# Feature-major inputs and outputs in an eight-core decoder trunk, with weights and sample values waited for slot by slot

**Trace summary.** How to read it: one execution, slowest core, us unless ns; L and a number is a source line. 1 busy time by engine, 2 the same in 40 slices (tenths; PEclk the granted TensorE clock), 3 DMA queues, 4 the chain that set the end, 5 groups by cost and what they waited for, 6 DMA issues and landing times.

```text
span 3817.2 us, 50938 instructions; the slowest of 8 cores (3750.1 to 3817.2 us)
## 1 busy us (share of the span) xinstructions
PE 3189.2 (84%) x17848; PEld 1570.1 (41%) x17848; DVE 1671.7 (44%) x3610; ACT 917.9 (24%) x1590; POOL 276.6 (7%) x349
## 2 busy tenths in 40 slices
PE   5499999787798989968778999887878999896894
PEld 4364444334343434433346444332433444343332
DVE  2442355363443434443635246527343434443453
ACT  2321020332222112123223102143132202213312
POOL 1000000011000000000100000002100000000110
PEclk8578899878799999978788999986979999997886
DMA  7322223177222322333861323409603132322652
GB/s 155 68 29 28 30 33 48 32 123 111 37 34 34 39 28 28 40 57 58 125 117 19 39 35 38 63 6 166 98 12 39 23 45 24 43 34 35 98 80 89
DMA packets 258176, 213.79 MB, mean 56 GB/s; under 512 B 6772, under 2 KB 216972, under 8 KB 257770
## 3 DMA queue, kind: packets, MB, share of 16 engines
q0 software_dynamic: 244992, 173.04, 33.7%
q1 hardware_dynamic: 12938, 37.50, 3.0%
HBM read 366.00 MB, written 19.62 MB: 101 GB/s over the span
## 4 chain that ended last, share of the span: by engine, by line
PE 72%; DMA 12%; DVE 7%; ACT 5%; issue 4%; DVEq 0%; SPq 0%; ACTq 0%; POOLq 0%; POOL 0%
PE PSA L214 61%; DMA TT<-ck 6%; PE PSA L372 3%; PE PSA L240 3%; DVE TB L1068 3%; ACT TB L581 3%; DMA WB<-w_in_c 2%; DVE TT L951 2%; PE PSA L307 1%; DMA WB<-w_o 1%; DMA TT<-xp 1%; ACT RS L585 1%; PE PSA L317 1%; DMA WB<-w_v 1%; DVE TT L1124 1%
## 5 line engine op out<-in xcount | busy, mean ns | idle before, releaser
L214 PE MATMUL PSA<-H,WB 128*128 128x512 bf16 (+1 forms) x8704 | 1671.3, 353 | 105.7 <-DMA WB<-w_in_c 97.1
L214 PEld LDWEIGHTS PSA<-H,WB 128*128 128x128 bf16 x8704 | 758.4, 100 | 1013.2 <-issue 276.3
L214 PE MATMUL PSA<-YA,WB 128*128 128x512 bf16 (+1 forms) x3840 | 706.4, 344 | 8.9 <-DVE YA L1092 5.5
L214 PEld LDWEIGHTS PSA<-YA,WB 128*128 128x128 bf16 x3840 | 326.2, 99 | 389.6 <-issue 62.3
L1068 DVE SCALAR_TENSOR_TENSOR TB<-TT,PSA 128x256 bf16<-128x256 bf16 x512 | 215.6, 421 | 345.3 <-PE PSA L511 241.5
L593 ACT ACTIVATE YA<-PSA 128x512 bf16<-128x512 f32 (+1 forms) x368 | 193.2, 546 | 491.6 <-PE PSA L214 491.3
L820 DVE TENSOR_TENSOR XP<-PSA,XP 128x512 f32<-128x512 f32 (+1 forms) x320 | 182.0, 586 | 274.2 <-PE PSA L214 274.1
L1011 DVE TENSOR_TENSOR TT<-PSA,TT 128x512 f32<-128x512 f32 (+1 forms) x160 | 91.2, 587 | 473.2 <-PE PSA L214 473.2
L593 ACT ACTIVATE TT<-PSA 128x512 f32<-128x512 f32 (+2 forms) x225 | 115.9, 538 | 737.3 <-PE PSA L214 611.1
L240 PE MATMUL PSA<-TB,onesb 128*128 128x256 bf16 (+1 forms) x576 | 116.8, 373 | 210.2 <-ACT TB L581 204.0
L809 DVE SCALAR_TENSOR_TENSOR H<-XP,GV,RS 128x256 bf16<-128x256 f32 (+1 forms) x576 | 217.7, 453 | 130.3 <-ACT RS L588 130.3
(11 more groups left out here) (155 smaller groups left out, 2268.6 us busy)
## 6 DMA issues: line engine op xcount, KB each, us to landing
TT<-ck POOLq DMA_DIRECT2D x64, 512.0 KB, 7.9
TT<-cv POOLq DMA_DIRECT2D x64, 512.0 KB, 8.7
WB<-w_in_c POOLq DMA_DIRECT2D x64, 512.0 KB, 6.0
WB<-w_in_ab POOLq DMA_DIRECT2D x40, 512.0 KB, 6.5
WB<-w_k POOLq DMA_DIRECT2D x16, 512.0 KB, 14.8
TT<-xp SPq DMA_DIRECT2D x8, 1024.0 KB, 10.0
WB<-w_v POOLq DMA_DIRECT2D x16, 512.0 KB, 9.9
WB<-w_out_ab POOLq DMA_DIRECT2D x16, 512.0 KB, 5.9
```

The lines of the kernel that those rows point to most:

```text
L214: mm = pe.matmul(PSA[:, b, 0:n], lhsT=wv[:, kc, col0:col0 + 128], rhs=src[:, kc, t0:t0 + n], start=(kc == 0), stop=(kc == nk - 1))
```

**Timings so far.**

- time, median of 3 runs: 3781.27 us (3758.73 to 3852.15)
- profiled execution: its own time, span of the slowest core: 3818.7 us, 3817.2 us
- spans of the 8 cores: 3750.1 to 3817.2 us
- busy: PE, DVE, ACT: 84%, 44%, 24%
- chain that ended last: PE 72%, DMA 12%, DVE 7%, ACT 5%, issue 4%
- DMA share in the first attention (783 to 883 us): 1.03 of 16 engines, 157 GB/s

**Task.**

```python
D_MODEL = 1024; BATCH = 8; SEQ = 2048; DEPTH = 4; DEC_BATCH = 128; N_MEM = 256; XA_HEADS = 4

def rms_norm(x, g):
    xf = x.astype(jnp.float32)
    y = xf * lax.rsqrt(jnp.mean(xf * xf, axis=-1, keepdims=True) + EPS)
    return (y * g.astype(jnp.float32)).astype(x.dtype)

def pool_sgu_mixer(h, pool_buf, pos0, w_in, pool_maps, pool_scale, sgu_w, sgu_b, sgu_g, w_out):
    z = h @ w_in                                   # xa, ga, u, v, gb of 1024 columns each
    ...
    pooled = causal_multi_pool(ext, L, pos0)       # windows 2, 4, 8, 16 over tokens
    ya = (pooled, per group, @ pool_maps) * pool_scale * jax.nn.silu(ga)
    vn = rms_norm(v, sgu_g)
    yb = u * chunk_spatial_mix(vn, sgu_w, sgu_b) * jax.nn.silu(gb)
    return jnp.concatenate([ya, yb], axis=-1) @ w_out, ext[:, -POOL_CTX:], vn

def short_conv_mixer(h, conv_buf, w_in, conv_w, w_out):
    z = h @ w_in                                   # bg, cg, xc, g of 2048 columns each
    ext = jnp.concatenate([conv_buf, cg * xc], axis=1)
    y = conv_w[0] * ext[:, 0:L] + conv_w[1] * ext[:, 1:L + 1] + conv_w[2] * ext[:, 2:L + 2]
    return (bg * y * jax.nn.silu(g)) @ w_out, ext[:, -CONV_CTX:]

def memory_kv(mem, g, w_k, w_v):
    mn = rms_norm(mem, g)
    return mn @ w_k, mn @ w_v                      # in heads

# for each of 4 layers: even = pool_sgu_mixer, odd = short_conv_mixer, then both groups cross-attend:
        kp, vp = memory_kv(mem_prompt, norm_mem_g[i], w_k[i], w_v[i])
        xp = xp + cross_attend(rms_norm(xp, norm_xattn_g[i]), kp, vp, w_q[i], w_o[i])
        xs = xs + cross_attend(rms_norm(xs, norm_xattn_g[i]), cache_mem_k[i], cache_mem_v[i], w_q[i], w_o[i])
# and at the end y = rms_norm(x, norm_final_g)
```

**Patch.** All inputs that used to be transposed on the chip arrive feature-major, prepared on the host: x (with the sample tokens behind the prompt), the memory tokens, both states, the gains as one table of 216 columns, and a transposed copy of the gating weights. y and the four new states leave feature-major too. The transposes and their evictions go. The memory tokens are loaded first and x behind them, straight into `XP`, one transfer for each block. The factor of the memory norm is worked out once, into `RSM`, with a ones matmul, and each layer multiplies it in with eight VectorE operations. The last norm writes into `XP`, which is stored block by block. In the odd layers a weight piece is waited for just before the projection that uses it. In attention the load of the values of sample s waits for the use of sample s - 2 rather than for a later matmul. The token blocks stay as they are.

```diff
-    xp_d = din("xp", [SEQ, D]); xs_d = din("xs", [NS, D]); mem_d = din("mem", [256, D])
-    spool_d = din("spool", [2, NS, 15, D]); sconv_d = din("sconv", [2, NS, 2, 2 * D])
+
+    x_d = din("x", [128, 8, NT]); mem_d = din("mem", [128, 8, 256])
+    spool_d = din("spool", [2, 128, 8, 15, NS]); sconv_d = din("sconv", [2, 128, 16, 2, NS])
+    gains_d = din("gains", [128, 216])
...
+    y_d = dout("y", [128, 8, NT])
+    npp_d = dout("npp", [2, 128, 8, 15]); nps_d = dout("nps", [2, 128, 8, 15, NS])
+    ncp_d = dout("ncp", [2, 128, 2, 16]); ncs_d = dout("ncs", [2, 128, 16, 2, NS])
...
-            for q8 in range(8):
-                xst = TT[:, q8 % 2, 0:2048].rearrange("p (a b) -> p a b", a=2)
-                pe.wait_ge(t_in[q8 % 2], T.val("t_in%d" % (q8 % 2), ("x", q8)))
...
+            def mem_norm():
+                pe.wait_ge(pool_s, T.val("pool", "onesb"))
+                pe.wait_ge(act_s, T.val("act", "memsq"))
+                b = next_acc()
+                claim(("memn",), b)
                 for kc in range(8):
...
+                    mm = pe.matmul(PSA[:, b, 0:256], lhsT=onesb[:], rhs=memsq[:, kc, :], start=(kc == 0), stop=(kc == 7))
+                mm.then_inc(ps_full[b], 1)
...
-                pe.wait_ge(dve_s, T.val("dve", ("memst", i)))
-                for kc in range(8):
-                    b = next_acc()
-                    for hb, hk in claim(("mt", i, kc), b):
-                        pe.wait_ge(ps_free[hb], hk + 1)
-                    pe.transpose(out=PSA[:, b, 0:128], in_=memst[:, 0, kc * 128:(kc + 1) * 128], identity=ident[:])
-                    pe.transpose(out=PSA[:, b, 128:256], in_=memst[:, 1, kc * 128:(kc + 1) * 128],
-                                 identity=ident[:]).then_inc(ps_full[b], 1)
+                pe.wait_ge(dve_s, T.val("dve", ("mnt", i)))
...
-                pe.wait_ge(t_in[0], T.val("t_in0", ("spool", l)))
-                for a in range(2):
-                    for cc in range(8):
-                        b = next_acc()
-                        for hb, hk in claim(("sp", l, a, cc), b):
-                            pe.wait_ge(ps_free[hb], hk + 1)
-                        pe.transpose(out=PSA[:, b, 0:120], in_=spt[:, a, cc * 128:(cc + 1) * 128],
-                                     identity=ident[0:120, 0:120]).then_inc(ps_full[b], 1)
...
-                for hb, hk in claim(("npp", l), 4, 5):
-                    pe.wait_ge(ps_free[hb], hk + 1)
-                pe.wait_ge(act_s, T.val("act", ("xal", l, 7)))
-                for cc in range(8):
-                    mm = pe.transpose(out=PSA[0:32, 4 + cc // 4, (cc % 4) * 128:(cc % 4) * 128 + 128], in_=XAL[:, cc, :],
-                                      identity=ident[:])
...
-                        s = {name: weights((name, l, half, pr)) for name in ("cg", "xc", "bg", "gg")}
                         for jj in range(2):
                             fc = half * 8 + pr * 2 + jj
                             for name in ("cg", "xc", "bg", "gg"):
-                                proj((name, l, fc), (name, l, half, pr), wview(s[name], 8), jj * 128, 8, H, gate)
+                                s = weights((name, l, half, pr))
+                                proj((name, l, fc), (name, l, half, pr), wview(s, 8), jj * 128, 8, H, gate)
                                 gate = no_gate
...
-                    return mm
+                    if s < NS - 1:
+                        mm.then_inc(v_read, T.up("v_read", (i, s)))
+                    else:
+                        mm.then_inc(ps_full[5], 1)
...
-                pe.wait_ge(dve_s, T.val("dve", ("yst", bi)))
-                m = 128 if bi < 4 else NS
-                for tl in range(4 if bi < 4 else 1):
-                    for hf in range(2):
-                        b = next_acc()
-                        for hb, hk in claim(("y", bi, tl, hf), b):
-                            pe.wait_ge(ps_free[hb], hk + 1)
-                        for k in range(4):
-                            mm = pe.transpose(out=PSA[0:m, b, k * 128:(k + 1) * 128],
-                                              in_=yst[:, hf * 4 + k, tl * 128:tl * 128 + m], identity=ident[:])
-                        mm.then_inc(ps_full[b], 1)
...
-            def mem_norm(i):
-                act.wait_ge(t_in[2], T.val("t_in2", ("mem", i)))
-                if i:
-                    act.wait_ge(*full(("pv", i - 1, 15, 1)))
-                for a in range(2):
-                    if a:
-                        act.wait_ge(act_s, T.val("act", ("memsq", i, 0)))
-                    act.activation(out=TB[:, 1, 0:1024], in_=memst[:, a, :], func=AF.Square,
-                                   accum_out=VST[:, a:a + 1]).then_inc(act_s, T.up("act", ("memsq", i, a)))
+            def mem_norm():
+                act.wait_ge(t_in[2], T.val("t_in2", ("mem", 0)))
+                act.activation(out=memsq, in_=memst, func=AF.Square).then_inc(act_s, T.up("act", "memsq"))
                 act.wait_ge(pool_s, T.val("pool", "EPSC"))
-                act.wait_ge(act_s, T.val("act", ("memsq", i, 1)))
-                act.activation(out=VST[:], in_=VST[:], func=AF.Sqrt, bias=EPSC[:, 0:1],
-                               scale=1.0 / D).then_inc(act_s, T.up("act", ("memrt", i)))
+                act.wait_ge(*full(("memn",)))
+                b = bank_of(("memn",))
+                act.activation(out=RSM[:], in_=PSA[:, b, 0:256], func=AF.Ln, bias=EPSC[:, 0:1], scale=1.0 / D).then_inc(ps_free[b], 1)
+                act.wait_ge(*freed(("memn",)))
+                act.activation(out=RSM[:], in_=RSM[:], func=AF.Exp, scale=-0.5).then_inc(act_s, T.up("act", "rsm"))
...
             def mem_norm(i):
-                dve.wait_ge(act_s, T.val("act", ("memrt", i)))
-                dve.reciprocal(out=VST[:], in_=VST[:]).then_inc(dve_s, T.up("dve", ("memr", i)))
-                dve.wait_ge(dve_s, T.val("dve", ("memr", i)))
-                for a in range(2):
-                    last = dve.tensor_scalar(out=memst[:, a, :], in0=memst[:, a, :], scalar1=VST[:, a:a + 1], scalar2=None, op0=ALU.mult)
-                last.then_inc(dve_s, T.up("dve", ("memst", i)))
+                dve.wait_ge(t_in[2], T.val("t_in2", ("mem", i)))
+                if i == 0:
+                    dve.wait_ge(act_s, T.val("act", "rsm"))
+                for kc in range(8):
+                    last = dve.scalar_tensor_tensor(out=mnt[:, kc, :], in0=memst[:, kc, :], scalar=gcol(64 + i * 8 + kc), in1=RSM[:],
+                                                    op0=ALU.mult, op1=ALU.mult)
+                last.then_inc(dve_s, T.up("dve", ("mnt", i)))
 
             def memory(i):
-                for kc in range(8):
-                    b = bank_of(("mt", i, kc))
-                    dve.wait_ge(*full(("mt", i, kc)))
-                    dve.tensor_scalar(out=mnt[:, kc, :], in0=PSA[:, b, 0:256], scalar1=gcol(64 + i * 8 + kc), scalar2=None,
-                                      op0=ALU.mult).then_inc(ps_free[b], 1)
...
+                dve.wait_ge(t_in[0], T.val("t_in0", ("spool", l)))
+                for cc in range(8):
+                    w = POOL_W[cc // 2]
+                    last = dve.tensor_reduce(out=CSUM[:, cc, :], in_=spt[:, cc, 16 - w:15, :].rearrange("p r s -> p s r"),
+                                             axis=AX.X, op=ALU.add)
+                last.then_inc(dve_s, T.up("dve", ("csum", l)))
...
-                    last = dve.scalar_tensor_tensor(out=yst[:, kc, 0:n], in0=XP[:, kc, t0:t0 + n], scalar=gcol(112 + kc),
+                    last = dve.scalar_tensor_tensor(out=XP[:, kc, t0:t0 + n], in0=XP[:, kc, t0:t0 + n], scalar=gcol(112 + kc),
                                                     in1=RS[:, 0:n], op0=ALU.mult, op1=ALU.mult)
-                last.then_inc(dve_s, T.up("dve", ("yst", bi)))
...
-                        pool.wait_ge(*full(("den", i, s - 1)))
+                        pool.wait_ge(v_read, T.val("v_read", (i, s - 2)))
...
+            sp.dma_start(out=GV[:], in_=gains_d).then_inc(g_in, 16)
+
+            def x_load():
+                for bi in range(5):
+                    t0, n = BLK[bi]
+                    sp.dma_start(out=XP[:, :, t0:t0 + n], in_=x_d[:, :, t0:t0 + n]).then_inc(x_in[bi], 16)
...
                 sp.wait_ge(t_out[0], T.val("t_out0", ("nm", l, 1)))
-                sp.dma_start(out=spt, in_=spool_d[j].rearrange("(a s) r c -> (s r) a c", a=2)).then_inc(
+                sp.dma_start(out=spt, in_=spool_d[j]).then_inc(
                     t_in[0], T.up("t_in0", ("spool", l), 16))
...
-                sp.wait_ge(*freed(("npp", l)))
-                sp.dma_start(out=npp_d[j], in_=OST[17:32, :]).then_inc(o_out, T.up("o_out", ("npp", l), 16))
-                sp.wait_ge(*freed(("nps", l)))
-                sp.dma_start(out=nps_d[j][:, 14, :], in_=OST[0:16, :]).then_inc(o_out, T.up("o_out", ("state", l), 16))
+                for bi in sorted({blk_of(SEQ - 1), 4}):
+                    sp.wait_ge(*freed(("xa", l, 7, bi)))
```

(131 more changed lines are left out.)

218 lines of the change are left out of this document (41 added, 177 removed).

**Outcome.** The kernel now needs 7.1% less time.

The kernel got faster. The ratio of its time to that of the kernel before is 0.9287 (95% interval 0.9219 to 0.9354), some 3770 us before against 3501 us after, so about 269 us less. (In some runs of either kernel the cores of a die ran at a lower clock; the ratio leaves these out, and the plain medians, 3816.71 and 3711.47 us over four runs each, don't.)

The account below looks back on a forecast made before the run. TensorE was taken to bound the projections, and a chain through DMA the start. Odd-layer waits 90 + start 45 + end 47 + smaller terms 35 = 217 us, from 3781 to about 3565 us, between 3505 and 3630.

Parts of the forecast that it names:

- the odd layers' joint wait for four weight pieces: In the odd layers TensorE waits 14 times for the last piece, 97.1 us; waiting in its own place saves 90 us.
- The clock as the way to no gain: Odd layers' matmuls fall from granted clock 0.95 to 0.83, adding 170 us: 3735 us; chance of within 2%: 0.04.
- The start: Before the first norm, a DMA chain: memory tokens first and no transposes win 45 us, sharing loss allowed for.
- keys and values are done near 55 us and the pool state follows 15 us later: At the start: memory keys and values done near 55 us instead of 102, pool state some 15 us later, from 121.
- The end: Last norm and stores: four blocks drop from 22.9 to about 9 us each, 55 less 8 for the last store: 47 us.
- The small terms: Memory norm three times (5 us each) and state transposes on the path in four layers (about 5 us each): 35 us.
- the step that a shorter norm gives its whole length back: Memory norm, three times: 5 us each counted as won.
- The value loads in attention: In attention, values loaded earlier win nothing, since the DMA engines are full there.

**Why the prediction was right, and what its sum missed.**

The forecast was 3781 - 217, about 3565 us, faster, within 3505 to 3630. The direction held, and the gain was larger than the sum, about 269 us, which puts the ratio times 3781 at 3512 us, in the range but close to its low end. The kernel after itself, at about 3501 us, lies just below it.

**The main cause is the odd layers' joint wait for four weight pieces, and its full price.** With nothing changed in the old kernel but that wait, it took 3634.6 us, a ratio of 0.9652, 131 us less. With the joint wait put back into the new kernel it took a ratio of 0.9625, some 125 us more than without. The forecast had the mechanism right (the fourth piece is loaded only when its predecessor is spent, and is needed three projections later) and sized it by the idle time alone, 90 of the 97 us on the list. That is the term that was too small. TensorE stood still for 49.5 us in each odd layer, and after each pause of some 7 us its granted clock was 0.50 (1.2 GHz) for about 3 us, so the 3200 matmuls of a layer took 585.0 us where they take 570.2 without pauses: 2 x (49.5 + 14.8) = 129 us. That the idle time does it was shown by filling the pauses with matmuls of no use: each single group of 320 then took 57.03 us instead of 58.4 to 59.9, and the kernel got 23 us faster with its pauses still there. By the Trainium skill, TensorE: Matmul & The Clock Gate, Part 1 ("What's actually happening"), the clock is halved when TensorE has lately been idle and comes back with sustained work; by that rule, the trace agrees, 8 matmuls in the first 3 us after an empty pause against 15 after a filled one.

**The clock as the way to no gain** was the wrong way round. The forecast feared that matmuls without a pause would bring the clock from 0.95 to 0.83 and cost 170 us. In the new kernel the granted clock within the first odd layer is 1.00 on all eight cores. The 0.83 was read from the slowest core; it and one neighbour had it, and the six other cores of the same profile had 0.99 in the same stretch: it was no property of unbroken matmuls. Why these two had it is not shown. The 0.95 of an odd layer came of the slow restarts: with the joint wait alone removed, the layer's matmuls had 1.00. The same page's note on a peak-current limiter says that the clock of a die drops to 13/16 once three of its cores run dense matmuls; here eight cores did for 495 us at 1.00, so in this profile the measurement decides against it.

**The start** gave 37.5 us where 45 were forecast, and by another way. The step that failed is that keys and values are done near 55 us and the pool state follows 15 us later. They were done at 78 us and the state was in at 96. The forecast allowed for weights and x sharing the DMA engines, but not enough: the last of the first four pieces of w_k landed at 52.6 us, about when keys and values were to be done. The DMA engines were busy for 97% of the first 96 us, up from 76% of the first 118 us before. Two other orders of the same transfers changed little: with x held back until w_k had landed, the first value projection started at 131.7 us, and with three quarters of x behind the pool state at 123.7 us, against 129.2. That their work and not its order sets the time fits this, but is argued and not shown. By the Trainium skill, DMA: Bandwidth & Descriptors, "Queues, rings and completion order", an engine takes the queue rows it has work for in turn; with x in flight the first four w_k took until 52.6 us to land, and without it until 24.2, which agrees. The first norm's first multiplication came only 125.0 - 98.3 = 26.7 us earlier. The other 10.8 us were not in the sum, so it was in part luck that the term came near. The old kernel's norm matmuls stood in TensorE's order behind the transposes of the pool state. In the new one ScalarE and TensorE have two pieces of the norm ready when the state lands, and the time from the first multiplication to the first value projection is 129.2 - 98.3 = 30.9 us instead of 166.7 - 125.0 = 41.7.

**The end** was sized right: 47 us forecast, 50.9 found. One block follows the other in 8.9 us instead of 22.9, as summed from square, matmuls and two activations.

**The small terms** came to 35 us in the forecast, 15 for the memory norm and 20 for the states, and some 37 us were found, but not where they were forecast: the near match is luck. From the first matmul of the output projection to where it goes on behind the memory keys and values, the part with the memory norm, three layers took 203.2 us together before and 203.9 after. In the first of them the norm itself did get shorter, 4.4 us instead of 7.0 between the matmuls on its two sides. But TensorE, which had transposes to do there in the old kernel, now stands still: its granted clock is 0.67 over the next 5.2 us, where it had 1.00, and the matmuls of keys and values took 17.6 us instead of 15.9. The wait for w_o behind them, 14.5 us instead of 13.5, took the rest. What failed is the step that a shorter norm gives its whole length back. The gain of 18.6 us in these stages came further on, in the next norm. Before the first odd layer the old chain has the transposes of the convolution state with their copies (921.5 to 925.3 us on core 5), and then a load of an activation table of 1.28 us in ScalarE; the new chain has neither. If that load was due to the memory norm's square root, which is argued only, the memory norm gave some 4 us through it. Each odd layer gave, beyond waits and clock, about 8 us at its end, where the old order put the states' transposes before the next norm: from the last matmul to the first query projection 47.1 us became 39.1. The two even layers gave 2 us. So the states gave 30 us and more instead of 20: 18.6 + 16 + 2 is some 37, with the memory norm's part in it.

**The value loads in attention**, forecast at nothing, gave nothing: four times queries and attention took 659.6 us before and 661.9 after. They wait for keys from DMA engines that are full: the share was 1.10 of 16 engines at 165 GB/s in the first attention before and 1.09 at 165 GB/s after (core 5, 733 to 830 and 692 to 785 us).

The terms found on core 5 are 129 for the joint wait, 37.5, 50.9 and 37 (with -2 for attention), together some 252 of its 251.3 us. Only the joint wait was also run alone; the other terms are read from one profile of each kernel. The ratio compares the slowest cores, which gives 269 us with an uncertainty of some 25. Part of the other 18 us is the choice of the core: in its profile of the kernel before core 5 was the fastest, at 3750.1 us, where the runs beside the experiments took 3760 to 3767 us, and in the kernel after it was the slowest.

**What to carry to other kernels.**

A pause of TensorE is paid twice, in its own length and in the slow matmuls behind it; here 6 to 7 us of waiting cost another 2 us each time, so read the matmuls' total beside the list of waits. Wait for each piece of a ring where it is used: a joint wait turns a load with 20 us of slack into a pause. Before summing a chain of transfers at the start, look at the DMA share: where it is near 1, as the 0.97 here, a new order moves the wait more than it shortens it (2.5 us later and 5.5 us earlier in the two orders tried). And where a change takes work from TensorE, ask whether it then stands still: the memory norm without transposes was 2.6 us shorter, and 1.7 of them went to slower matmuls behind it.

**What the runs showed of the hardware.**

The granted clock was 0.50 for 3 us behind a stretch of 6.1 us without a matmul, and 0.50 to 0.54 in the first 3 us behind all seven pauses of an odd layer; 26 matmuls in a pause of 7.5 us kept it at 1.00. While SyncE issued 8 MB of x it was held: the issue of the five transfers took 41.2 us, and with x held back until w_k had landed 35.6 us, where the next store was issued right behind them, at 60.1 us.
